# A hybrid attention layer on eight cores: the order of the query slots, the spread of the compressed chain and of the norms

## Chip, cores and metric

The kernel runs on all eight cores of one Trainium2 chip. Each pair of cores holds one of the four sequences; of its 32 query tiles of 128 rows one core takes the even and the other the odd ones (16 "slots" each), while both project keys and values for all 4096 positions. The metric is device microseconds of the slowest core. Engines: PE (matmuls), DVE, ACT and POOL (elementwise work), SP (issues most DMAs).

## The reference, cut to what matters

```python
h = rms_norm(x, g_attn); z = h @ w_in
o_fox = fox_attention(...)               # 8 heads, causal, decay exp(c_q - c_k)
# native sparse attention, 8 heads in 2 key groups, per query block of 128:
p_cmp = masked_softmax(q @ kc + bias)    # 255 compressed keys
o_cmp = p_cmp @ vc
imp   = sum over heads of p_cmp @ overlap
imp   = where(forced, 1e4, where(valid, imp, -1))
sel   = top_k(imp, 16)                   # 16 of 64 blocks of 64 keys
o_slc = softmax(q @ k[sel] + bias) @ v[sel]
o_win = softmax over the last 512 keys
o_nsa = sum of gates * (o_cmp, o_slc, o_win)
x = x + (sig(g_a) * (o_fox @ w_fox) + sig(g_b) * (o_nsa @ w_nsa)) @ w_out
x = x + relu(rms_norm(x) @ w_ff1)**2 @ w_ff2
return rms_norm(x)
```

For the first 1024 positions there are at most 16 valid blocks, so all of them are selected.

## The kernel before

**Projection.** Eight groups of four tiles of x. A tile is loaded by SP into one of two buffers (`xts`, L562), normed on ACT (`norm_act`: square with sum L940, two small steps, scaled copy L946), turned by eight PE transposes (`tr_a`, L959) and copied with its gain by DVE (`norm_dve`, L1322). Per group PE first makes the values of each tile (two results of eight matmuls, the "value part"), then sixteen groups of eight matmuls for keys and queries (n = 0 to 15, four PSUM banks in turn; n from 8 on has half the columns) and one for gates. ACT and DVE share the evacuations (L825, L829; L1360, L1364); n = 4 and 5 need two swaps on ACT (L819, L820) and one long operation on DVE (L1352). In the value part, each tile j is preceded on ACT by the norm of tile j+2, and followed on PE by its turning. POOL stores the own tiles of h and the queries to DRAM.

**Attention.** `slot_order()` writes one list of steps, and each engine walks through that list and emits its own part, so the list is the program order of all engines. A slot g has three branches: fox over 2g+2 key tiles, window over up to 6, selected over 2g+2. One key tile of a branch is a *unit*: scores by PE (`qk`) into one of two PSUM pairs, one exp of 128x1024 on ACT (L858), for fox a scaling of V (`vp`; even tiles DVE L1409, odd ones POOL L738), for the window and the last selected tiles a multiplication (`pm`; POOL L747, DVE L1418, L1421), and four units later the product with V on PE (`pv`). After a branch, `fin` closes it: ACT (L864) and DVE (L1427) copy the sums from PSUM to `EV`, DVE divides (L1430 to L1443), POOL adds the branches (`sum`, L758, L764). PE then turns the slot's outputs (`o_tr`) and DVE copies them (`o_out`, L1517).

The *compressed chain* of a slot (`cmp_steps`) yields, for each of two key groups, scores (`c_qk`), exps (`c_exp`, L875), sums (`c_sum`), the accumulation over heads for the ranking (`c_acc`, L1461, L1464), a turn (`c_tr`), its copy (`c_eT`, L1498), the product (`c_pv`) and its scaling (`c_on`); then the ranking (`c_imp`, `c_top`) and its turn into rows of QA that switch blocks off (`c_pn`, `c_pno`). A `None` in it is a pause. `branch()` advances it by `pace` steps per unit. The chain of slot g+1 runs within slot g, behind the tail (outputs) of slot g-1, at 66 steps over the slot's units, and what is left is emitted at the end of the slot. Chain, tail and ranking share PSUM bank 6. Slots run from 0 to 15.

**Merge and MLP** follow, with the weights that POOL converts to bf16 during the attention (`wg` steps, three conversions each).

## Time and profile before

| | |
|---|---|
| runs shown (3) | median 1999.62 us (1994.11 to 2002.34) |
| profiled execution | 1997.36 us, span 1995.8 us on its slowest core |
| spans of the eight cores | 1983.2 to 1995.8 us |
| busy | PE 1663.2, ACT 993.5, DVE 881.9, PEld 926.6, POOL 466.5 us |

Busy time is the sum over the whole span; the stages have different limits, so it is read by stretch. The projection ends near 376 us, the attention runs from 406 to 1274 us, merge and MLP from there. An entry of the waits names the waiting engine and line, then what released it.

### The profile page before, as it was taken

Reading aid. Unit: us, or ns where it says so; the run is one execution under the profiler, and the core shown is the slowest. Engines: PE = TensorE matmul, PEld = TensorE weight load, DVE = VectorE, ACT = ScalarE, POOL = GpSimd, SP = SyncE. Lnnn points to the kernel's source line nnn. Section 1 sums busy time; section 2 is a strip of 40 time slices with the busy share of each in tenths; the row PEclk is TensorE's granted clock in tenths of the full one; section 3 lists DMA queues with packets and bytes.
Section 4 is the critical chain, followed back from the end, with each engine's and each line's share of the span. In section 5 each row is a group of like instructions: output and inputs, shape, how many; then the busy total and the mean of one; then the engine's idle time right before and its main releaser. Section 6 shows DMA issues by size and latency. Waiting matters only on the chain.

```text
span 1995.8 us, 41430 instructions; the slowest of 8 cores (1983.2 to 1995.8 us)
## 1 busy us (share of the span) xinstructions
PE 1663.2 (83%) x14656; PEld 926.6 (46%) x14656; DVE 881.9 (44%) x1624; ACT 993.5 (50%) x1590; POOL 466.5 (23%) x456
## 2 busy tenths in 40 slices
PE   6788999846666677888878888799999999999897
PEld 3444555623343444555555545444444444444343
DVE  1333433356666676666655555123234042151322
ACT  3344453134455688889989889624223042140221
POOL 3000001123433445444445245022210000000000
PEclk9899999855577899889988989899999999999998
DMA  9932223963222212211222022521036447346252
GB/s 177 189 96 75 64 86 70 153 83 60 40 40 40 40 40 40 40 19 30 41 33 31 18 33 73 158 68 53 1 95 189 139 144 220 101 146 212 98 157 106
DMA packets 132395, 174.55 MB, mean 87 GB/s; under 512 B 42905, under 2 KB 99489, under 8 KB 131267
## 3 DMA queue, kind: packets, MB, share of 16 engines
q1 hardware_dynamic: 113300, 122.33, 21.0%
q0 software_dynamic: 18896, 49.56, 15.6%
q8 instruction: 125, 2.05, 0.4%
q14 instruction: 74, 0.61, 0.1%
HBM read 191.47 MB, written 46.70 MB: 119 GB/s over the span
## 4 chain that ended last, share of the span: by engine, by line
PE 57%; ACT 16%; DVE 10%; issue 10%; DMA 4%; SPq 1%; POOL 1%; DVEq 1%; ACTq 0%; POOLq 0%
PE pair L950 55%; ACT arena L858 11%; DMA arena<-xf 2%; ACT arena L875 1%; ACT arena L940 1%; DVE arena L1418 1%; DVE arena L1464 1%; DVE arena L1409 1%; ACT arena L946 1%; DMA out<-arena 1%; DVE arena L1498 1%; SPq L626 1%; DMA arena<-ohc 0%; POOL arena L764 0%; ACT arena L924 0%
## 5 line engine op out<-in xcount | busy, mean ns | idle before, releaser
L950 PE MATMUL pair<-arena 128*128 128x65 bf16 (+10 forms) x13936 | 1618.5, 279 | 238.3 <-DVE arena L1498 47.7
L950 PEld LDWEIGHTS pair<-arena 128*128 128x128 bf16 (+2 forms) x13936 | 878.9, 103 | 946.1 <-issue 413.4
L858 ACT ACTIVATE arena<-pair 128x1024 bf16<-128x1024 f32 x634 | 619.2, 1030 | 177.4 <-PE pair L950 173.0
L896 ACT ACTIVATE arena<-pair 128x512 f32<-128x512 f32 x128 | 76.0, 597 | 313.4 <-PE pair L950 310.4
L738 POOL TENSOR_TENSOR arena<-arena 128x520 bf16<-128x520 bf16 x136 | 163.8, 1213 | 287.8 <-PE pair L950 276.2
L1409 DVE TENSOR_TENSOR arena<-arena 128x520 bf16<-128x520 bf16 x136 | 132.3, 999 | 51.2 <-PE pair L950 51.2
L1568 DVE SCALAR_TENSOR_TENSOR arena<-pair,arena 128x512 bf16<-128x512 f32 x128 | 88.0, 690 | 120.1 <-ACT arena L896 120.1
L747 POOL TENSOR_TENSOR arena<-arena 128x512 bf16<-128x512 bf16 x90 | 112.5, 1273 | 21.7 <-ACT arena L858 21.3
L1538 DVE TENSOR_TENSOR arena<-pair,arena 128x512 f32<-128x512 f32 x32 | 20.6, 686 | 199.8 <-PE pair L950 199.8
L768 POOL TENSOR_SCALAR arena<-arena 128x1024 bf16<-128x1024 f32 x16 | 17.9, 1117 | 302.6 <-ACT arena L915 302.6
L1322 DVE TENSOR_TENSOR arena<-pair,arena 128x1024 bf16<-128x1024 bf16 x32 | 39.1, 1224 | 105.1 <-PE pair L959 97.2
L1551 DVE TENSOR_TENSOR arena<-pair,arena 128x512 f32<-128x512 f32 x32 | 22.1, 692 | 118.5 <-PE pair L950 118.5
L774 POOL TENSOR_TENSOR arena<-arena 128x512 bf16<-128x512 f32 x32 | 40.4, 1264 | 145.2 <-DVE arena L1554 145.2
L1418 DVE TENSOR_TENSOR arena<-arena 128x512 bf16<-128x512 bf16 x90 | 60.9, 697 | 16.0 <-ACT arena L858 15.8
L1421 DVE TENSOR_TENSOR arena<-arena 128x1024 bf16<-128x1024 bf16 x47 | 34.3, 738 | 70.7 <-ACT arena L858 70.7
L884 ACT ACTIVATE arena<-pair 128x512 f32<-128x512 f32 x32 | 19.1, 597 | 92.1 <-PE pair L950 92.0
L718 POOL DMA_DIRECT2D q_own<-arena x8 | 4.5, 559 | 245.6 <-ACT arena L831 245.6
L1464 DVE SCALAR_TENSOR_TENSOR arena<-arena 128x15 f32<-128x15 f32 (+15 forms) x96 | 53.4, 556 | 8.9 <-DVE arena L1461 0.2
L924 ACT ACTIVATE arena<-arena 128x1024 f32<-128x1024 f32 x16 | 16.8, 1052 | 81.0 <-DVE arena L1538 50.9
L1352 DVE SCALAR_TENSOR_TENSOR arena<-pair,arena 128x512 bf16<-128x512 f32 x16 | 39.9, 2495 | 38.2 <-ACT arena L820 38.2
L825 ACT ACTIVATE arena<-pair 128x512 bf16<-128x512 f32 x24 | 14.3, 597 | 64.4 <-PE pair L950 64.4
L940 ACT ACTIVATE arena<-arena 128x1024 bf16<-128x1024 f32 x32 | 33.7, 1053 | 23.3 <-DMA arena<-xf 14.6
(138 smaller groups left out, 955.9 us busy)
## 6 DMA issues: line engine op xcount, KB each, us to landing
arena<-wf_bf SPq DMA_DIRECT2D x256, 128.0 KB, 3.3
arena<-wf_bf SPq DMA_DIRECT2D x128, 256.0 KB, 4.2
arena<-xf SPq DMA_DIRECT2D x32, 512.0 KB, 4.5
wf_bf<-wf POOLq DMA_DIRECT2D x32, 512.0 KB, 12.0
arena<-xo SPq DMA_DIRECT2D x16, 512.0 KB, 5.1
out<-arena SPq DMA_DIRECT2D x16, 512.0 KB, 2.8
h_own<-arena POOLq DMA_DIRECT2D x8, 512.0 KB, 6.7
q_own<-arena POOLq DMA_DIRECT2D x8, 512.0 KB, 3.1
```

What stands on the lines that cost most here:

```text
L738: e.tensor_tensor(VPs[j % 4], VF[:, j, :, :], wv, ALU.mult).then_inc(*e_vpP.up((g, j)))
L747: e.tensor_tensor(P3[:, 0:4, :], P3[:, 0:4, :], EBW[:, j - 2 * g + 4, 0:4, :], ALU.mult).then_inc(*e_pmP.up(u))
L774: e.tensor_tensor(MT[:, c, tsl], t1, t2, ALU.add).then_inc(*f_mt.up((stl, c)))
L858: e.activation(Pts[n % 5], scores(u)[:, :], AF.Exp, scale=SCALE).then_inc(*e_ex.up(u))
L896: e.activation(sqr[n % 2], bank(2 + ffc % 4)[:, 0:512], AF.Square).then_inc(*g_sq.up(n))
L940: e.activation(xns[b], xts[b], AF.Square, accum_out=sss[b]).then_inc(*a_step.up(("a0", j)))
L950: return e.matmul(o, lhsT, rhs, start=first, stop=last, skip_group_check=True)
L1352: v.scalar_tensor_tensor(dst, o.rearrange("p (b l) -> p b l", l=16), c01[:, 0:1], swp.rearrange("p (b l) -> p b l", l=16), ALU.mult, ALU.a ...
L1409: v.tensor_tensor(VPs[j % 4], VF[:, j, :, :], wv, ALU.mult).then_inc(*e_vpD.up((g, j)))
L1418: v.tensor_tensor(P3[:, 4:8, :], P3[:, 4:8, :], EBW[:, j - 2 * g + 4, 4:8, :], ALU.mult).then_inc(*e_pmD.up(u))
L1464: i_ = v.scalar_tensor_tensor(ac, sb[:, r, 0:ncol], cs, ac, ALU.mult, ALU.add)
L1568: v.scalar_tensor_tensor(ATt[:, ffc, :], bank(2 + ffc % 4)[:, 0:512], 0.0, sqr[n % 2], ALU.is_gt, ALU.mult).then_inc(*g_at.up(n))
```

## The change

It does four things. (1) Slots run in the order 7, 8, 6, 9, 5, 10, 4, 11, 3, 12, 2, 13, 1, 14, 0, 15; buffers go by place in that order. (2) The chain of the next slot starts with the selected branch of the running one and goes on through the next slot's fox and window; the rest is emitted before its selected branch. Outputs are emitted apart from the chain when bank 6 is free. (3) Slots 0 to 3, where all blocks are selected, leave out accumulation, ranking and its turn; the rows of QA are cleared ahead (four memsets before the stage, and `c_zero` at slot 3). (4) Norms in the projection: one in the value part, three among the key and query groups (after n = 1, 4, 7 on ACT, n = 4, 7, 11 on PE, n = 4, 6, 10 on DVE). `c_pv` uses only the rows that exist.

```diff
+ALL_SELECTED = 4
+SEQ = (7, 8, 6, 9, 5, 10, 4, 11, 3, 12, 2, 13, 1, 14, 0, 15)
+CHAIN = (42, 56)
 def slot_order():
+        if d[1][0] == "sum" and d[1][2] == "slc" and (tails or out6[0]):
+            continue
+    def outputs():
+        if tails and tails[0][0] <= at[0] and not in6[0] and not out6[0]:
+            _, g = tails.pop(0)
+            out6[0] = True
+            yield ("o_tr", g)
+            later(2, ("o_out", g))
+    def bank6(step):
+        while out6[0]:
+            yield None
+        in6[0] = True
+        yield step
     def cmp_steps(g):
+        ranked = g >= ALL_SELECTED
         for grp in range(2):
-            yield ("c_qk", g, grp, 0)
+            yield from bank6(("c_qk", g, grp, 0))
...
-            yield ("c_acc", g, grp, 0)
-            yield None
-            yield ("c_acc", g, grp, 1)
+            if ranked:
+                yield ("c_acc", g, grp, 0)
+                yield None
+                yield ("c_acc", g, grp, 1)
...
+    def paced(g, n_units):
+        return cmp_steps(g), [CHAIN[g >= ALL_SELECTED] / (0.88 * n_units), 0.0]
+    chain, pace = paced(SEQ[0], len(fox) + len(win))
-    for g in range(16):
+    for p, g in enumerate(SEQ):
+        yield from branch(g, "fox", fox, chain, pace)
...
+        yield from branch(g, "win", win, chain, pace)
...
+        for step in chain:
+            if step is not None:
+                yield step
+            else:
+                yield from ready(("o_out",))
+        if p < 15:
+            nf, nw, _ = units_of(SEQ[p + 1])
+            chain, pace = paced(SEQ[p + 1], len(slc) + len(nf) + len(nw))
+        yield from branch(g, "slc", slc, chain, pace)
 def act(e):
-                if j + 2 < 32:
-                    norm_act(e, j + 2)
+                if tt == 0:
+                    norm_act(e, j + 3)
...
+                if stl < 7 and n in (1, 4, 7):
+                    norm_act(e, stl * 4 + 4 + n // 3)
 def pe(e):
-                if j + 2 < 32:
+                if tt == 1:
                     tr_a(j + 2)
...
+                if stl < 7 and n in (4, 7, 11):
+                    tr_a(stl * 4 + 4 + (n - 3) // 4)
 def dve(v):
+                if stl < 7 and n in (4, 6, 10):
+                    norm_dve(stl * 4 + 4 + n // 5)
...
+        for b in range(2):
+            v.memset(QA[b][64:128, 0:4, :], 0.0)
+            v.memset(QA[b][0:64, 4:8, :], 0.0)
```

Three places show how instructions move; all are on ACT. In the changed kernel L914 is the exp of a unit (L858 before), L933 that of the chain (L875), L920 the closing's copy (L864), L907 the weights of fox (L851), L998 to L1004 the norm (L940 to L946), L879 a key evacuation (L825), L873 and L874 the swaps (L819, L820); L831 and L800 are gates and value evacuations before.

The first is the projection. Before, from the end of one group into the next value part:

```order
L831 ACTIVATE arena<-pair1 128x48
L940 ACTIVATE arena<-arena 128x1024
L942 ACTIVATE arena<-arena 128x1
L944 ACTIVATE arena<-arena 128x1
L946 ACTIVATE arena<-arena 128x1024
L800 ACTIVATE arena<-pair0 128x8x64
L940 ACTIVATE arena<-arena 128x1024
L942 ACTIVATE arena<-arena 128x1
L944 ACTIVATE arena<-arena 128x1
L946 ACTIVATE arena<-arena 128x1024
L800 ACTIVATE arena<-pair2 128x8x64
```

In the change, in the key part:

```order
L879 ACTIVATE arena<-pair1 128x512
L998 ACTIVATE arena<-arena 128x1024
L1000 ACTIVATE arena<-arena 128x1
L1002 ACTIVATE arena<-arena 128x1
L1004 ACTIVATE arena<-arena 128x1024
L879 ACTIVATE arena<-pair2 128x512
L873 ACTIVATE arena<-pair1,arena 128x2x128
L874 ACTIVATE arena<-pair1,arena 128x2x128
L998 ACTIVATE arena<-arena 128x1024
L1000 ACTIVATE arena<-arena 128x1
L1002 ACTIVATE arena<-arena 128x1
L1004 ACTIVATE arena<-arena 128x1024
```

Norms stood one ahead of each value evacuation; now one stands between the first two key evacuations and one between the swaps of n = 4 and those of n = 5.

The second is the start of the attention. Before (slot 0):

```order
L851 ACTIVATE arena<-arena 128x16
L858 ACTIVATE arena<-pair0 128x1024
L875 ACTIVATE arena<-pair3 128x15 x4
L858 ACTIVATE arena<-pair1 128x1024
L858 ACTIVATE arena<-pair0 128x1024
L875 ACTIVATE arena<-pair3 128x15 x4
L858 ACTIVATE arena<-pair1 128x1024
L851 ACTIVATE arena<-arena 128x32
L858 ACTIVATE arena<-pair0 128x1024
L875 ACTIVATE arena<-pair3 128x31 x8
L858 ACTIVATE arena<-pair1 128x1024
```

In the change (slot 7):

```order
L907 ACTIVATE arena<-arena 128x128
L914 ACTIVATE arena<-pair0 128x1024
L914 ACTIVATE arena<-pair1 128x1024
L933 ACTIVATE arena<-pair3 128x127 x4
L914 ACTIVATE arena<-pair0 128x1024
L914 ACTIVATE arena<-pair1 128x1024
L914 ACTIVATE arena<-pair0 128x1024
L914 ACTIVATE arena<-pair1 128x1024
L914 ACTIVATE arena<-pair0 128x1024
L914 ACTIVATE arena<-pair1 128x1024
L933 ACTIVATE arena<-pair3 128x127 x2
```

The chain's exps (pair3) stood after every first to third exp of a unit; now six exps of units stand between its first four and the next ones.

The third is slot 0 itself. Before, with two exps of units between closings:

```order
L858 ACTIVATE arena<-pair1 128x1024
L864 ACTIVATE arena<-pair2 128x260
L858 ACTIVATE arena<-pair0 128x1024
L858 ACTIVATE arena<-pair1 128x1024
L864 ACTIVATE arena<-pair2 128x260
L858 ACTIVATE arena<-pair0 128x1024
L858 ACTIVATE arena<-pair1 128x1024
L864 ACTIVATE arena<-pair2 128x260
L858 ACTIVATE arena<-pair0 128x1024
```

In the change, where slot 0 stands between 14 and 15:

```order
L920 ACTIVATE arena<-pair2 128x260
L907 ACTIVATE arena<-arena 128x256
L914 ACTIVATE arena<-pair0 128x1024
L914 ACTIVATE arena<-pair1 128x1024
L933 ACTIVATE arena<-pair3 128x255 x2
L920 ACTIVATE arena<-pair2 128x260
L914 ACTIVATE arena<-pair0 128x1024
L933 ACTIVATE arena<-pair3 128x255 x2
L914 ACTIVATE arena<-pair1 128x1024
L920 ACTIVATE arena<-pair2 128x260
```

The closings of slot 14's selected branch and of slot 0's fox and window stand here within ten rows, as they did in slot 0 before, and the exps of the chain of slot 15 now stand among them.

## Rows read from the trace of the kernel before

Columns of the windows: stretch in us, its length, then busy us and (instructions) of PE, PEld, DVE, ACT and POOL, the granted clock, the DMA engines' share and GB/s.

**Rows 1.** page, part 2: granted TensorE clock in tenths, 40 slices of 49.9 us

```profile
PEclk9899999855577899889988989899999999999998
```

**Rows 2.** windows, by stage: projection, slots 0 to 6, 7 to 15, merge and MLP

```profile
37.00:376.00 339.00, 290.30 (x1908) 170.53 (x1908) 132.41 (x233) 138.71 (x276) 28.25 (x36) 0.95 0.47 104
...
406.00:713.00 307.00, 190.68 (x2267) 114.33 (x2268) 197.47 (x462) 168.07 (x305) 114.51 (x119) 0.67 0.31 49
713.00:1274.00 561.00, 457.01 (x6797) 296.78 (x6793) 324.84 (x605) 495.08 (x650) 247.95 (x218) 0.91 0.23 40
1274.00:1996.00 722.00, 683.17 (x3224) 310.89 (x3221) 214.75 (x295) 175.57 (x331) 59.50 (x49) 0.97 0.42 126
```

**Rows 3.** windows, by slot: 0, 3, 7, 14 and 15 (columns as above)

```profile
406.00:444.00 38.00, 16.60 (x150) 9.24 (x150) 20.23 (x74) 11.21 (x42) 7.65 (x14) 0.50 0.68 96
525.00:568.00 43.00, 27.61 (x332) 16.67 (x330) 26.31 (x64) 24.64 (x43) 16.64 (x17) 0.70 0.26 46
713.00:760.00 47.00, 36.90 (x565) 23.61 (x562) 34.17 (x69) 40.07 (x60) 23.41 (x21) 0.93 0.21 42
1128.00:1203.00 75.00, 60.59 (x925) 39.43 (x923) 42.24 (x76) 67.56 (x88) 31.92 (x28) 0.93 0.21 27
1203.00:1274.00 71.00, 59.31 (x909) 38.18 (x910) 28.47 (x40) 67.17 (x73) 27.56 (x22) 0.95 0.30 91
```

**Rows 4.** groups of instructions by line and form, all of the attention

```profile
L858 ACT ACTIVATE arena<-pair 128x1024 bf16<-128x1024 f32 x634 | 619.2, 1030 | 177.4 <-PE pair L950 173.0
```

**Rows 5.** groups by line, slots 7 to 14: the compressed chain

```profile
L1464 DVE SCALAR_TENSOR_TENSOR arena<-arena 128x143 f32<-128x143 f32 (+7 forms) x48 | 24.9, 519 | 4.1
...
L875 ACT ACTIVATE arena<-pair 128x143 f32<-128x143 f32 (+7 forms) x64 | 21.0, 349 | 0.0
...
L875 ACT ACTIVATION_READ_ACCUMULATOR arena<-pair 128x1 f32 x64 | 14.3, 223 | 0.0
```

**Rows 6.** waits, slots 0 to 6: us in total, times, longest

```profile
ACT arena L858 <- PE pair L950: 110.9, 62, 13.3
...
PE pair L950 <- DVE arena L1498: 41.2, 16, 6.4
```

**Rows 7.** waits, slots 7 to 14

```profile
PE pair L950 <- DVE arena L1517: 8.5, 8, 2.1
```

**Rows 8.** timeline in slot 6's closing: start, duration, engine, line, operation, idle before

```profile
716.03 0.43 DVE L1427 COPY arena<-pair 128x260 f32<-128x260 f32 x1 [0.89 <-PE pair L950]
...
718.10 0.69 DVE L1443 TENSOR_TENSOR arena<-arena 128x512 f32<-128x512 f32 x1 [0.17 <-DVE arena L1439]
```

**Rows 9.** waits, projection

```profile
PE pair L959 <- ACT arena L946: 25.6, 23, 4.9
...
ACT arena L940 <- DMA arena<-xf: 14.6, 6, 4.9
...
PE pair L950 <- DVE arena L1352: 8.4, 7, 1.2
...
PE pair L950 <- issue: 6.4, 1, 6.4
```

**Rows 10.** timeline, the projection's fourth group of tiles

```profile
196.47 0.60 ACT L825 ACTIVATE arena<-pair 128x512 bf16<-128x512 f32 x1 [4.01 <-PE pair L950]
...
199.93 0.60 ACT L825 ACTIVATE arena<-pair 128x512 bf16<-128x512 f32 x1 [2.86 <-PE pair L950]
...
206.18 2.49 DVE L1352 SCALAR_TENSOR_TENSOR arena<-pair,arena 128x512 bf16<-128x512 f32 x1 [1.04 <-ACT arena L820]
...
216.06 1.06 ACT L940 ACTIVATE arena<-arena 128x1024 bf16<-128x1024 f32 x1
...
217.99 1.15 ACT L946 ACTIVATE arena<-arena 128x1024 bf16<-128x1024 f32 x1
```

**Rows 11.** timeline, the projection's second group: tile 8 on DVE

```profile
108.12 1.23 DVE L1322 TENSOR_TENSOR arena<-pair,arena 128x1024 bf16<-128x1024 bf16 x1 [7.57 <-DMA h_own<-arena]
```

**Rows 12.** timeline, end of the compression

```profile
404.49 0.91 DVE L1388 MEMSET arena<- 128x1024 bf16 x1 [0.26 <-issue]
```

276 lines of the change are left out of this document (142 added, 134 removed).

## The prediction

> **What bounds the kernel now.** I read the stages first. [rows 1] is the granted TensorE clock over forty slices: it is high, falls to the lower of its two levels (0.5 is 1.2 GHz of 2.4) in slices 8 to 10 and climbs back over four more. [rows 2] puts numbers on that. The projection takes 339 us with PE busy for 290; slots 0 to 6 of the attention take 307 us, at a mean clock of 0.67, with PE busy 191 and ACT 168; slots 7 to 15 take 561 us at 0.91, with ACT busy 495 (88%); merge and MLP take 722 us with PE busy 683. So the last stage is bound by PE, slots 7 to 15 nearly by ACT, and slots 0 to 6 by nothing: every engine is idle for over a third of them.
>
> A unit is one key tile of one branch; it costs one exp of 128x1024 on ACT, 634 in all at 0.98 us of ACT each (619.2/634, [rows 4]). A slot has 4g+4 units for fox and selected and up to 6 for the window: 6, 12, 18, 22, then 4 more each time, to 70 in slot 15. Slots 0 to 6 hold 148 units, slots 7 to 15 hold 486. That is 2.07 us a unit before 713 us and 1.15 after it. The reason is in [rows 6]: in the early stretch ACT waits 110.9 us for PE's scores, and PE in turn 41.2 us for one step of the compressed chain (the copy of the turned weights, L1498). A chain of nearly fixed length hangs on each slot, and a small slot has too few units to cover it. At slot 0, PE is busy for 16.6 of 38 us and its clock stays at 0.50; at slot 7, busy for 36.9 of 47, it has 0.93 [rows 3].
>
> **The change, term by term.** *Attention.* The order 7, 8, 6, 9, 5, ... 0, 15 with the chain of the next slot begun at the selected branch gives each of 15 chains 34 to 40 units, about what slot 7 has now; only the first chain has just 22 (slot 7's own fox and window). What does a slot cost with such cover? Slot 7 takes 47 us for 38 units and its chain, slot 14 takes 75 us for 66 [rows 3]: (75-47)/(66-38) = 1.00 us a unit, and 47-38 = 9 us for chain, three closings and window. (Slot 15, with no chain to run, takes 71 us for 70 units, which agrees with the slope.)
> - All units and chains at that price: 634 x 1.00 + 16 x 9 = 778 us.
> - The slots between 7 and 14 ran the wide chains 8 to 15. Chains 0 to 7 have half the columns or fewer, one block to turn, and 0 to 3 lose their accumulation and ranking. The accumulation alone is 48 instructions for 24.9 us in eight chains, and the compressed exps 21.0 us [rows 5]. I take 6 us for a narrow chain: 8 x (6-9) = -24 us. Bounds: 0 and -8 x 9.
> - Now the turned output of the slot before and the next chain's first matmuls follow each other on bank 6, and PE waits 8.5 us for it in eight slots [rows 7]. In the new table the chain starts while no output is due. 16 x 1.06 = -17 us; bounds 0 and -17.
> - The first slot squeezes its chain into 22 units at nearly three steps a unit. The nearest row is slot 3: 22 units with a whole chain in 43 us, though at a clock of 0.70 [rows 3]. Between 22 (nothing) and 43 (all of it) I take 34, that is +12.
> - Slots 0 to 3 close three branches within 6 to 22 units. One closing runs on DVE from 716.03 to 718.79, 2.8 us [rows 8]; three in the six units of slot 0 are 8.4 us where its units take 6, and POOL's sums wait behind them. For the four slots together +8; bounds 0 and, if they keep slot 3's 43/22 = 1.95 us a unit, 58 x 0.95 = +55.
> - Ranking dropped in four slots: on DVE, which is idle for a third of this stage, nothing further. The clearing of four halves of QA ahead of the stage is on the path: the memset of 128x1024 takes 0.91 [rows 12], so four of half that are 1.8 us. Loads of q and of the ranking mask sit on SP behind a scores matmul two slots back, some 8 units ahead of need at the tightest (slot 14): nothing.
>
> Sum: 778 - 24 - 17 + 12 + 8 = 757 us, where 307 + 561 = 868 stand: **-111 us**.
>
> *The clock in this sum.* The price of a unit is read at 0.93, so it supposes that the clock stays up. At the low level PE's share of a unit is what counts: 457/486 = 0.94 us at 0.91, so 1.71 us at 0.50. By the rows the stage is entered low, at 0.50, and were the whole first slot run there it would cost 38 x (1.71-1.19) = 20 us more (1.19 being what a unit averages in my sum, 757/634). I count none of it apart from the +12. The Trainium skill (TensorE: Matmul & The Clock Gate, "What's actually happening") states that the low level is the default and that activity releases it; the trace agrees, 0.50 where PE is busy 44% of the time and 0.93 where it is 79%. By that rule the dense first slot frees itself, but the section "HAM oscillation" also says that waits between bursts throttle it again: that is the last rival below.
>
> *Projection.* Norms are four at a time in the part on values now, and PE's turning matmuls wait 25.6 us for them in 23 waits, with 6.4 more in one wait that has no releaser in the profile [rows 9]; 14.6 us of this is ACT itself waiting for rows of x. After the change one norm stands in that part and three among the sixteen key and query groups, with the turns of PE and the copies of DVE. All 32 us can go. What takes their place: a norm is 3.1 us of ACT (216.06 to 219.14, [rows 10]) put in front of evacuations. Worked over one such part, with 1.73 us for a group of keys (the evacuations two groups apart start at 196.47 and 199.93, [rows 10]), the worst place is group 5: its two swaps come behind the norm that follows group 4, 12.8 us into the part, DVE's 2.49 us behind them end at about 16.2, and the matmuls that reuse the bank are ready at 15.9. With DVE's own norm copies a further half microsecond goes. That is about 1 us a part, and PE's wait at the same place is now 8.4 us in seven parts [rows 9]: a draw. Two early waits stay: tile 8 can't be written before the store of h has landed at 108.1 [rows 11], and norm 6 will find its x late while DMA is full. I take 32 kept as 30 and, with restarts at the low clock gone (+2), the memsets (-1.8): **-30 us**. Bounds: -5 (evacuations held 3 us a part) and -45 (every microsecond of PE's 49 idle but four).
>
> *Cover that could go.* Weight conversions are issued at each slot's start by POOL; the last three now come some 70 units ahead of the end, and their loads are still behind slot 15's fox. Merge and MLP: unchanged, 722 us.
>
> The profiled execution took 1997.4 us (span 1995.8), 2 us under the median of the runs shown. 1997.4 - 111 - 30 = **1856 us**, which I give for the median as well.
>
> **Rivals.**
> 1. *Small slots stay bound by their closings.* Single buffers (the copied sums, the window's output) tie the closings of slots 0 to 3 to POOL's sums and to the slot before; PE stands behind them in order. For it: 2.8 us each on DVE, three in six units. Against it: in slot 0 now the waits are the chain's [rows 6]. Time: +55 instead of +8, so 1856 + 47 = 1903.
> 2. *The spread norms don't pay*: ACT's evacuations become what PE waits for, as much as it waited for norms, or the late rows of x hold ACT in front of them. Then the projection gains nothing: 1886.
> 3. *More than I count*: chain costs only ACT's part. Then 634 x 1.01 (slot 15's pace) + 16 x 4 (exps of the chain, 21.0 us and 14.3 for their reads in eight, [rows 5]) = 704, and 1997.4 - 164 - 30 = 1803; about half of that step is likelier, 1828.
> 4. *Slower*: in the attention, waits of the chain spread over all slots thin out PE's work everywhere, the clock that fell only in slots 0 to 3 now falls throughout, and PE at 1.71 us a unit is the bound: 634 x 1.71 = 1084 us, 1997.4 + 216 - 30 = 2183. It needs the low level for more than 270 of the 634 units (141 us at 0.52 each) to eat the gain. For it: the stage is entered at 0.50, and the early slots stayed there for 76 us or more. Against it: a PE that is the bound is busy, and busy stretches have 0.93. The Trainium skill's section on oscillation, named above, describes such a loop; the trace of slots 7 to 15 doesn't show one.
>
> **How the numbers follow.** Forecast 0.60, rival 1 0.14, rival 2 0.08, rival 3 0.14, rival 4 0.04. The predicted time is the forecast's, 1856. The fast end takes in half of rival 3 with the projection's best bound (1828 - 15 = 1813), the slow end rival 1 with 10 us of rival 2: 1913. About one in six lies outside. A measurement of this kernel tells half a per cent, 10 us, from no change. Forecast and rivals 1 to 3 are all faster by more than that: 0.95; both halves failing at once leaves 0.02 for no change, and rival 4, less a mild form of it, 0.03 for slower.
>
> **What would show it.** Right: the stretch of 634 exps takes 740 to 775 us, no slot above 1.3 us a unit but the first and slot 0, clock 0.85 or more throughout, ACT busy near 88%; PE's waits for the norms (L946) almost gone and the projection some 30 us shorter. Wrong: a slot at 2 us a unit or a clock of 0.5 after the first slot (rivals 1, 4); PE waiting for ACT's evacuations in the projection (rival 2); the stage under 725 us (rival 3). If merge and MLP differ from 722 us by over 5, I have missed a link.

## The result: 0.976 of the time before, a third of what was forecast

The changed kernel takes **1951.3 us** (median of 4 runs) against 1999.2 for the kernel before beside it (4 runs); the ratio is **0.976**, 95% interval 0.973 to 0.979. Forecast was 1856 with a range from 1813 to 1913, so the sign held and the size did not: 48 us gained, 143 expected. (Some executions here and below, one of these four among them, were disturbed as a whole; the ratios and the times in what follows leave them out, which puts the changed kernel at 1950.3.)

The profiled execution took 1949.6 us with a span of 1948.0. Page, part 2, of the changed kernel, the clock over 40 slices, beside [rows 1]:

```profile
PEclk9899999678888686979897978899999999999998
```

The dip to 0.5 in slices 8 to 10 is gone, but the whole attention now swings between 0.6 and 0.9. Windows of the changed kernel by stage: projection, slots 7, 8, 6 and 9, the rest of the attention, merge and MLP (columns as in [rows 2]):

```profile
37.00:375.00 338.00, 299.87 (x2328) 190.32 (x2328) 142.92 (x253) 144.68 (x288) 30.47 (x41) 0.94 0.54 116
375.00:589.00 214.00, 171.07 (x2267) 108.06 (x2267) 130.05 (x276) 167.21 (x254) 92.69 (x89) 0.82 0.24 44
589.00:1230.00 641.00, 500.58 (x6771) 320.55 (x6769) 356.41 (x695) 493.18 (x699) 260.61 (x245) 0.82 0.23 44
1230.00:1948.00 718.00, 681.07 (x3224) 310.36 (x3220) 214.70 (x295) 175.82 (x331) 59.45 (x49) 0.98 0.40 127
```

The attention starts at 374.7 us, not 408.0, as forecast. It then takes 855 us where 866 stood and 757 were forecast. Merge and MLP are as they were (718 and 722). So the whole miss is in one stage. Its 634 exps, told apart by slot and branch (from the start of a branch's first exp to that of the next branch), say where:

| | before, us | after, us |
|---|---|---|
| slots 0 to 6, all branches (148 units) | 305 | 214 |
| slots 7 to 15, fox (216 units) | 249 | 327 |
| slots 7 to 15, window (54) | 71 | 57 |
| slots 7 to 15, selected (216) | 241 | 257 |

The small slots gained 91 us, and the forget-gate (fox) branches of the big ones lost 78 of them again. Windows of the changed kernel: fox and selected branch of slot 11, then of slot 15:

```profile
737.00:777.00 40.00, 33.72 (x443) 23.17 (x439) 24.26 (x51) 25.93 (x35) 14.57 (x15) 0.57 0.15 22
783.00:811.00 28.00, 23.23 (x289) 14.13 (x286) 10.32 (x21) 24.59 (x42) 6.98 (x8) 0.94 0.09 19
1140.00:1189.00 49.00, 34.78 (x571) 24.87 (x568) 32.17 (x66) 33.05 (x46) 20.81 (x19) 0.73 0.01 2
1195.00:1230.00 35.00, 29.18 (x341) 17.44 (x341) 7.22 (x12) 31.54 (x34) 4.48 (x4) 0.90 0.51 163
```

Fox of slot 11 has 24 units and takes 1.65 us for each, at a clock of 0.57; its selected branch, as many units, 1.18 at 0.94. ACT, which sets the pace at 1.0 us a unit where nothing else does, is idle for a third of fox. Waits of the changed kernel in the attention (us in total, times, longest):

```profile
ACT arena L914 <- PE pair L1008: 186.9, 128, 5.7
...
PE pair L1008 <- DVE arena L1490: 32.8, 35, 5.7
PE pair L1229 <- DVE arena L1552: 19.3, 9, 5.1
...
PE pair L1215 <- DVE arena L1586: 8.0, 4, 3.4
...
PE pair L1008 <- DVE arena L1586: 4.7, 2, 3.8
...
PE pair L1229 <- DVE arena L1586: 3.6, 2, 2.0
```

L914 is the exp (L858 before), L1490 DVE's closing copy, L1552 the end of the ranking, L1586 the turned output's copy. ACT waits 187 us for scores, no less than the 173 of the kernel before [rows 4].

### The profile page after: what moved, and what is told of

Same layout as the page of the kernel before. It is cut to its first block, busy times and chain, and to the rows that moved or that the text cites. A ratio compares the mean times of both kernels' runs of the same rounds, so it can differ in the third digit from the quotient of the medians.

```text
span 1948.0 us, 41223 instructions; the slowest of 8 cores (1936.0 to 1948.0 us)
## 1 busy us (share of the span) xinstructions
PE 1673.0 (86%) x14652; PEld 942.8 (48%) x14652; DVE 847.5 (44%) x1534; ACT 991.5 (51%) x1590; POOL 459.0 (24%) x456
## 4 chain that ended last, share of the span: by engine, by line
PE 63%; ACT 12%; DVE 10%; issue 9%; DMA 3%; SPq 1%; DVEq 1%; ACTq 0%; POOL 0%; POOLq 0%
PE pair L1008 62%; ACT arena L914 9%; DVE arena L1481 2%; ACT arena L933 1%; DMA arena<-xf 1%; DVE arena L1472 1%; DVE arena L1527 1%; DVE arena L1524 1%; PE pair L1017 1%; DMA out<-arena 1%; ACT arena L920 1%; DMA arena<-ohc 1%; SPq L679 1%; ACT arena L982 0%; DVE arena L1532 0%
## 5 line engine op out<-in xcount | busy, mean ns | idle before, releaser
L1008 PE MATMUL pair<-arena 128*128 128x65 bf16 (+11 forms) x13936 | 1632.9, 281 | 197.0 <-ACT arena L914 44.2
L1008 PEld LDWEIGHTS pair<-arena 128*128 128x128 bf16 (+3 forms) x13936 | 893.8, 104 | 908.8 <-issue 376.0
L914 ACT ACTIVATE arena<-pair 128x1024 bf16<-128x1024 f32 x634 | 624.5, 1034 | 192.4 <-PE pair L1008 186.9
L791 POOL TENSOR_TENSOR arena<-arena 128x520 bf16<-128x520 bf16 x136 | 154.4, 1138 | 215.0 <-PE pair L1008 214.6
L1472 DVE TENSOR_TENSOR arena<-arena 128x520 bf16<-128x520 bf16 x136 | 107.0, 792 | 55.5 <-PE pair L1008 53.4
L800 POOL TENSOR_TENSOR arena<-arena 128x512 bf16<-128x512 bf16 x90 | 115.1, 1306 | 39.1 <-ACT arena L914 39.0
L1481 DVE TENSOR_TENSOR arena<-arena 128x512 bf16<-128x512 bf16 x90 | 75.9, 883 | 30.0 <-ACT arena L914 30.0
L807 POOL CAST arena<-arena 128x508 bf16<-128x508 f32 (+15 forms) x32 | 20.4, 637 | 182.2 <-ACT arena L933 182.2
L1490 DVE COPY arena<-pair 128x260 f32<-128x260 f32 x48 | 20.5, 426 | 62.8 <-PE pair L1008 62.8
L998 ACT ACTIVATE arena<-arena 128x1024 bf16<-128x1024 f32 x32 | 33.7, 1053 | 23.1 <-DMA arena<-xf 15.7
```

Source lines behind the costliest of these rows:

```text
L791: e.tensor_tensor(VPs[j % 4], VF[:, j, :, :], wv, ALU.mult).then_inc(*e_vpP.up((g, j)))
L800: e.tensor_tensor(P3[:, 0:4, :], P3[:, 0:4, :], EBW[:, j - 2 * g + 4, 0:4, :], ALU.mult).then_inc(*e_pmP.up(u))
L914: e.activation(Pts[n % 5], scores(u)[:, :], AF.Exp, scale=SCALE).then_inc(*e_ex.up(u))
L998: e.activation(xns[b], xts[b], AF.Square, accum_out=sss[b]).then_inc(*a_step.up(("a0", j)))
L1008: return e.matmul(o, lhsT, rhs, start=first, stop=last, skip_group_check=True)
L1472: v.tensor_tensor(VPs[j % 4], VF[:, j, :, :], wv, ALU.mult).then_inc(*e_vpD.up((g, j)))
```

## The experiments

The theories are numbered as they came up: 1 to 3 with the ascending order, 4 with the pace, 5 with the lapped chain, 6 with the last run. In short they say that fox is slow because (1) closings of small slots beside a wide chain stop PE and lower its clock, (2) many chain steps fall on each unit, (4) work stands in order on DVE, (5) the serial chain is long, (6) the ranking holds DVE as one block; theory 3 says that the turns of small and big slots are what the change gains by.

Attention below is the time from the start of the first of the 634 exps to the end of the last, median of the eight cores of the profiled run; a change of some 5 us in it is read with care, since cores of one run differ by up to 15, and by 26 in the run with the weighting on POOL. The kernel before has 870 by this measure, the changed one 855.

| kernel | us, median | ratio to before (95%) | attention, us |
|---|---|---|---|
| changed kernel | 1950.3 | 0.976 (0.973, 0.979) | 855 |
| before, norms spread | 1961.0 | 0.981 (0.979, 0.983) | 869 |
| ascending slots | 1944.3 | 0.972 (0.970, 0.974) | 847 |
| more PE work in fox | 1959.5 | 0.980 (0.978, 0.983) | 866 |
| both closing copies on ACT | 1958.1 | 0.979 (0.977, 0.982) | 858 |
| steps over the whole way | 1935.1 | 0.966 (0.960, 0.972) | 840 |
| no slot ranked | 1883.5 | 0.940 (0.932, 0.949) | 784 |
| no compressed branch | 1803.1 | 0.900 (0.892, 0.908) | 699 |
| value weighting on POOL | 1990.5 | 0.995 (0.992, 0.998) | 895 |
| ascending, whole way | 1934.7 | 0.966 (0.964, 0.968) | 839 |
| whole way, mask late | 1930.7 | 0.965 (0.963, 0.967) | 827 |
| whole way, closings first | 1971.4 | 0.985 (0.982, 0.987) | 873 |
| ranking's arithmetic light | 1897.8 | 0.948 (0.946, 0.950) | 804 |
| mask late, sums on POOL | 1921.3 | 0.961 (0.956, 0.966) | 822 |
| mask late, closing product on POOL | 1929.7 | 0.965 (0.960, 0.969) | 835 |
| top 16 searched twice | 1977.3 | 0.988 (0.982, 0.994) | 881 |
| both on POOL | 1933.8 | 0.966 (0.960, 0.972) | 838 |
| halves of the chain lapped | 1922.3 | 0.962 (0.959, 0.965) | 825 |
| ranking in six steps | 1921.9 | 0.962 (0.959, 0.964) | 828 |

### The parts, the order, the clock, the closing copy

**Norms alone.** The kernel before with this part of the diff:

```
-                if j + 2 < 32:
-                    norm_act(e, j + 2)
+                if tt == 0:
+                    norm_act(e, j + 3)
...
+                if stl < 7 and n in (1, 4, 7):
+                    norm_act(e, stl * 4 + 4 + n // 3)
...
```

> The kernel before with the norms spread as in the change and nothing else. Both theories of the attention stage expect the projection to end about 33 us earlier, as it does in the profile after (374.7 against 408.0 us), and the rest to stay: 1966 us, within 1960 to 1973. If part of those 33 us were given back by the first attention slots (PE comes to them with another clock, the loads of q come later against it), it is 1975 to 1990.

The ratio of 0.981 is 37 us: three quarters of what the change gains comes from the norms. The attention's whole rearrangement is worth the other 11 to 14 us.

**Order undone.**

```
-SEQ = (7, 8, 6, 9, 5, 10, 4, 11, 3, 12, 2, 13, 1, 14, 0, 15)
+SEQ = tuple(range(16))
...
```

> The changed kernel with its slots in ascending order 0 to 15: the scheduler, the compressed branch from one selected branch to the next, the dropped ranking and the spread norms stay, only small and big slots by turns are undone. Theory 1 (the closings of a small slot and a wide chain together stop PE in the forget-gate branch of the big slot that follows, TensorE's clock falls, and that branch then runs PE-bound at 1.4 to 1.65 us per unit): the forget-gate branches of slots 8 to 15 come back to 1.0 to 1.25 us per unit, slots 0 to 6 stay slow, attention takes 810 to 840 us against 855, the kernel 1905 to 1935 us. Theory 2 (it is the density of chain steps that sets the rate, wherever they stand): the big slots gain, since their chain has 60 units instead of 40, and the small ones lose as much, attention within 845 to 875 us, the kernel 1940 to 1970. Theory 3 (the turns themselves are what the change gains by): slower than the changed kernel, 1970 to 2000.

1944.3 us, a little faster than the turns, and 847 us of attention: theory 2's ranges, 9 and 7 us outside theory 1's. Fox of slot 15 goes at 1.04 us a unit in place of 1.55, of slot 11 at 1.23 in place of 1.65; slots 0 to 3 take 127 us in place of 87. What the big slots win the small ones lose. Theory 3 is out.

**More work for PE.**

```
+                    mm(e, S[:, 0:512], identb, KS0[:, 0:512], True, True)
                     edge = j >= 2 * g
```

> The changed kernel with one more matmul of 512 columns on TensorE ahead of the scores of each of the 272 forget-gate units; its result is overwritten at once. Theory 1, if the added work leaves the clock as it is: fox branches are bound by PE at the low clock, so 272 x 0.2 to 0.43 us come on top, 2000 to 2060 us. Theory 1, if the added work keeps the clock up: the fox units go at 1.2 to 1.3 us instead of 1.5, 1890 to 1940 us. Theory 2 (PE waits for the chain and the closings on DVE, and its own clock is of no matter): the added work hides in PE's waits, 1945 to 1975 us.

Windows of this kernel, fox of slots 11 and 15:

```profile
737.00:776.00 39.00, 33.17 (x463) 19.76 (x462) 24.11 (x52) 25.36 (x34) 13.62 (x15) 0.82 0.09 17
1146.00:1196.00 50.00, 39.78 (x614) 24.80 (x614) 32.94 (x67) 34.06 (x47) 22.94 (x21) 0.86 0.01 2
```

The clock in these branches went from 0.57 and 0.73 to 0.82 and 0.86, and each took as long as before (38.8 and 39.6 us, 50.0 and 49.7). In slot 15 PE was busy 5.0 us longer for 0.3 us of time, so PE is not the bound there; in slot 11 its busy time stayed as well (33.2 and 33.7 us), and that branch alone does not tell. The time, 1959.5, is theory 2's; neither of theory 1's two came, and it falls as far as it rests on the clock.

**Closing copy on ACT.**

```
+                e.activation(EV[:, 0:4, :], bank(4)[:, 0:260].rearrange("p (h d) -> p h d", h=4), AF.Copy).then_inc(*e_ev.up((g, ph)))
...
-                v.tensor_copy(EV[:, 0:4, :], bank(4)[:, 0:260].rearrange("p (h d) -> p h d", h=4)).then_inc(*e_ev.up((g, ph)))
```

> The changed kernel with the closing copy of bank 4 moved from DVE to ACT, so that both closing copies stand behind each other on ACT; what DVE works out of them stays. Theory 1: the waits of PE on DVE's closing copy (32.8 us in 35) go, ACT gets 48 x 0.42 = 20 us more, which is not on the path where PE binds; the clock in the fox branches rises from 0.63 to 0.75 towards 0.9, 1900 to 1935 us. Rival: PE waits for ACT's copy instead, since that one waits until DVE's last multiplication of the closing before has left the one buffer, and ACT's exps wait behind it: 1945 to 1975 us.

The rival came: no gain. PE's 32.8 us on DVE's copy are gone, but its waits for ACT's copy rose from 14.5 to 34.7 us. The kernel without any compressed branch, below, keeps 32.6 us of waits for DVE's copy, so they are not what the chain adds.

### What the compressed branch costs

**Pace.**

```
-        return cmp_steps(g), [CHAIN[g >= ALL_SELECTED] / (0.88 * n_units), 0.0]
+        return cmp_steps(g), [CHAIN[g >= ALL_SELECTED] / (1.0 * n_units), 0.0]
```

> The changed kernel with the compressed branch spread over all the units up to the end of the next window branch, not over 0.88 of them: 1.4 steps to a unit in place of 1.6, and the six window units, which now go at 1.0 us without a step, get their share. Theory 2 (the rate of a unit follows from the steps laid on it; in the ascending order the forget-gate branches ran at 1.04, 1.13, 1.23, 1.28, 1.47 and 1.60 us for 0.93, 1.06 to 1.14, 1.22, 1.33, 1.59 and 2.0 steps): the forget-gate branches of the big slots fall from 1.5 to 1.3, the window units rise to 1.2, attention 825 to 845 us against 855, the kernel 1922 to 1943. Theory 4 (what counts is the work of the chain and of the closings, which waits in order on DVE, however it is laid out): within 8 us of the changed kernel, 1943 to 1959.

1935.1: 15 us faster than the changed kernel, inside theory 2's range and below theory 4's. Fox of slots 10 to 14 falls from 1.42-1.65 us a unit to 1.27-1.39, their window rises from 1.0 to 1.5-1.6.

**No ranking; no compressed branch.** The first sets the limit of ranked slots out of reach, the second empties the chain as well.

```
-ALL_SELECTED = 4
+ALL_SELECTED = 16
...
     def cmp_steps(g):
+        return
...
```

> The changed kernel with no slot ranked: the importance sums, the two top-16 searches and the mask of the selected blocks are left out in all 16 slots, so every block is selected, and each chain has 42 steps, not 56. Theory 2: 1.2 steps to a unit in the big forget-gate branches, which then go at 1.2 in place of 1.5 us; 12 x 33 x 0.3 = 119 us less, attention 730 to 760 us. Theory 4: what goes is the ranking's wait on PE (19.3 us) and at most its part of DVE's time; attention 800 to 835 us.

> The changed kernel with the compressed branch left out altogether: scores, exponentials, sums, ranking and values of it; its addend in the output is zero and every block is selected. Closings, outputs, windows and the weighting of the values stay. Theory 2: all units go at 1.0 us except around the closings, 634 + 48 x 1.0 to 1.5, attention 680 to 710 us, forget-gate branches of the big slots at 1.0 to 1.1. Theory 1 (the closings of small slots by themselves stop PE and drop its clock): the branches that follow a small slot stay above 1.2 us per unit, attention 730 to 780 us.

784 us lies between the two theories' ranges; 699 is theory 2's. The waits of ACT for scores, first without ranking, then without any compressed branch:

```profile
ACT arena L912 <- PE pair L1006: 121.3, 120, 5.8
```

```profile
ACT arena L912 <- PE pair L1006: 69.6, 76, 5.6
```

Against 699 us the ranking is 71 and the rest of the chain 85. ACT's waits fall with them from 187 to 121 to 70 us, and its busy time from 660 to 659 to 622. So of the 85 us 37 are ACT's own work and the rest waits, and the ranking is nearly all waits. Without the chain fox of slot 11 goes at 0.97 us a unit though it too follows a small slot: the closings alone don't do it, and with the two runs above theory 1 is out.

**Weighting on POOL.**

```
-            elif kind == "vp" and s[2] % 2 == 1:
+            elif kind == "vp":
...
```

> The changed kernel with the weighting of the values in the forget-gate units (one operation of 520 columns for each of 272 units, by turns on DVE and POOL) all on POOL: DVE gets rid of 136 x 0.69 = 94 us, POOL gets 136 x 1.05 = 143 us more on the 354 that it has. Theory 4 (steps of the chain and closings queue in order on DVE, of whose work these 94 us are a part): the forget-gate branches of big slots fall towards 1.3 us, attention 815 to 840 us, the kernel 1910 to 1938. Theory 2 in its plain form (hops between engines set the rate, not the length of DVE's queue): within 10 us of the changed kernel, 1941 to 1961. Rival: POOL, at 1.05 us for each and with the chain's cast between, holds the values back: slower, 1965 to 2000.

The rival came: 40 us of attention lost. The weightings that left DVE were 94 us, but its busy time in the attention fell by 3 only (487 to 484). Fox of the big slots stays at 1.35 to 1.6 (329 us in slots 7 to 15, 327 before the edit); on the profiled cores their window branches lost 36 us (57 to 93) and slots 0 to 6 another 16. Timeline of this kernel at the start of slot 14's window (L790 is a weighting, L1479 and L799 are window products):

```profile
1127.92 1.06 POOL L790 TENSOR_TENSOR arena<-arena 128x520 bf16<-128x520 bf16 x1
1128.21 6.58 DVE L1479 TENSOR_TENSOR arena<-arena 128x512 bf16<-128x512 bf16 x1 [4.72 <-ACT arena L912]
...
1128.94 5.57 POOL L799 TENSOR_TENSOR arena<-arena 128x512 bf16<-128x512 bf16 x5
```

DVE's product, which elsewhere takes 0.42 us, stands until six POOL operations in a row are through (1134.51) and ends at 1134.79. Ten window branches of this core have one such product of over 6 us, 65 us in all; the changed kernel has one.

**Pace in the ascending order; mask later; closings first.** The first is the two edits above taken together. The other two, on the kernel with the steps over the whole way, are these, one each:

```
-            for _ in range(5):
+            for _ in range(9):
                 yield None
             yield from bank6(("c_pn", g))
...
-CHAIN = (42, 56)
+CHAIN = (42, 60)
...
             later(4, ("pv", g, ph, j, ti))
+            yield from ready(("pv", "fin"))
             yield from ready(("pm", "vp"))
```

> The ascending order (1944 us) with the steps spread over the whole way to the end of the next window branch, as in the run that did this to the changed kernel (1935 us). Theory 2: the density of the late slots, already 0.93 to 1.1, falls to 0.82 to 0.95 and gives little; that of slots 4 to 10 falls from 1.3 to 2.5 steps by an eighth and gives some 10 us: 1930 to 1940 us. If the spreading were worth the same 16 us whatever the density, 1922 to 1930. Theory 4 (only the amount of work on DVE counts): 1940 to 1948.

> The changed kernel, steps spread over the whole way, and the turning of the mask on PE four steps further behind the ranking (9 empty steps in place of 5, 60 steps in a chain). Theory 2 in the form that PE, in order, stands before a step whose input is not there (19.3 us before the turned mask, up to 5.1 us at a time): these waits go, 1918 to 1930 us against 1935. Rival: the chain gets denser by 60/56 and the selected branch waits for its mask instead, 1932 to 1942.

> The changed kernel, steps spread over the whole way, with the last values and the closing of a branch issued ahead of the window products, the weighting of values and the chain's steps of the same unit, so that DVE comes to its closing copy sooner. PE's waits for that copy were 32.8 us in the changed kernel and 32.6 us in the kernel without any compressed branch, so they are a cost of its own, whatever the chain does. If DVE's queue ahead of the copy makes them: 1915 to 1930 us against 1935. Rival: DVE now stands before the copy until PE is through with the values, and the products behind it come late: 1935 to 1955.

1934.7, 1930.7 and 1971.4. The first is 10 us better than its base, as theory 2 had it and theory 4 had not. The second lies between its two ranges, 4 us better in time and 13 in the attention. The third is worse by more than its rival expected: DVE, in order, now stands before the copy (113 us of waits for PE, 71 with the same pace alone).

### DVE's time, the path, and where the work is done

**Ranking light, and search twice.**

```
-                        i_ = v.scalar_tensor_tensor(ac, sb[:, r, 0:ncol], cs, ac, ALU.mult, ALU.add)
+                        i_ = v.scalar_tensor_tensor(ac[:, 0:1], sb[:, r, 0:1], cs, ac[:, 0:1], ALU.mult, ALU.add)
...
-                v.max(m8[:, 0:8], imp[:, grp, :]).then_inc(*v_step.up(("m0", *s)))
...
```

```
+                for n in range(2):
+                    v.max(m8[:, 0:8], imp[:, grp, :]).then_inc(*v_step.up(("m0", n, *s)))
...
```

> The changed kernel with every step, hop between engines and wait of the chain kept, but most of the ranking's arithmetic left out: the eight sums of importance of a chain on one column in place of up to 255, one addition in place of four operations, and no search for the top 16, so that every block is selected. Without the ranking's steps the kernel took 1883 us against 1951. Theory 4 (DVE's time in order): most of these 68 us come from its operations, 1885 to 1910 us. Theory 2 (steps and hops): most of them stay, 1930 to 1950.

> The changed kernel (1951 us) with the four operations of each search for the top 16 done twice over: 24 x 0.75 = 18 us more of DVE, with the gaps between them some 24, and no step, hop or wait between engines added. Theory 4, one for one: 1967 to 1977 us. Theory 2 (steps and hops alone): 1946 to 1957 us.

The groups of the sums on DVE, first in the changed kernel, then with the light ranking:

```profile
L1527 DVE SCALAR_TENSOR_TENSOR arena<-arena 128x127 f32<-128x127 f32 (+11 forms) x72 | 35.6, 494 | 7.3 <-DVE arena L1527 0.5
...
L1524 DVE TENSOR_SCALAR arena<-arena 128x127 f32<-128x127 f32 (+11 forms) x24 | 19.8, 826 | 0.0
```

```profile
L1529 DVE SCALAR_TENSOR_TENSOR arena<-arena 128x1 f32<-128x1 f32 x72 | 30.5, 423 | 7.0
...
L1526 DVE TENSOR_SCALAR arena<-arena 128x1 f32<-128x1 f32 x24 | 4.9, 202 | 0.0
```

By such groups the light ranking takes 53 us off DVE (sums 55.4 to 35.4, the four operations behind them 26.4 to 4.9, searches 24.4 to 13.4); the attention is 51 us shorter. The half that is left, with its steps, is worth less: the run without any ranking takes the other 54 us off as well and is only 20 us shorter still (784). In the changed kernel the ranking stands on DVE almost without a break; its first and last operation in slot 15, timeline:

```profile
1178.92 0.67 DVE L1532 TENSOR_REDUCE arena<-arena 128x128 f32<-128x512 f32 x1
...
1183.47 0.25 DVE L1552 TENSOR_SCALAR arena<-arena 128x64 bf16<-128x64 f32 x1
```

That way is 70 us in the twelve ranked slots; with the doubled search it is 96, and the attention is 26 us longer (the ratio went from 0.976 to 0.988). Both results are theory 4's numbers, the second at the edge of its range; steps and hops were the same in both.

**Off DVE, onto POOL.** The sums of importance (c_acc) and the last product of a closing (fin), each now in POOL's loop over the order:

```
+            elif kind == "c_acc":
...
+                    e.tensor_tensor(sb[:, :, 0:ncol], sb[:, :, 0:ncol], wl, ALU.mult).then_inc(*k_acc.up((g, grp, 0)))
...
+                    e.tensor_tensor(sb[:, 0:2, 0:ncol], sb[:, 0:2, 0:ncol], sb[:, 2:4, 0:ncol], ALU.add).then_inc(*k_acc.up((g, grp, 1)))
...
+                    e.tensor_tensor(accp[:, grp, 1:1 + ncol], sb[:, 0, 0:ncol], sb[:, 1, 0:ncol], ALU.add).then_inc(*k_acc.up((g, grp, 3)))
```

```
+            elif kind == "fin":
...
+                    e.tensor_tensor(ons if ph == "slc" else onw, EV[:, :, 0:64], coef.rearrange("p (h o) -> p h o", o=1).broadcast_to([128, 8, 64]),
+                                    ALU.mult).then_inc(*e_fin.up((g, ph)))
```

> The kernel with the late mask (1930.7 us), and the sums of importance of each chain moved from DVE (55.4 us in 96 operations in the changed kernel) to POOL, there as one product and two additions for each group of four heads. Theory 4 in the form that the last run gave it (in the big forget-gate branches DVE's work in order lies on the path one for one: 53 us less of DVE, 54 us less of time): 1878 to 1900 us. Rival: POOL is now what the chain waits for, since it comes to these sums behind its share of the value weighting (1.14 us each): 1925 to 1950 us.

> The kernel with the late mask (1930.7 us), and the last multiplication of each closing (48 of 0.7 to 1.1 us on DVE, 40.7 us in all) moved to POOL. Theory 4, one for one: 1890 to 1905 us. Rival: the one buffer of the closing is given back later, since POOL comes to it behind its products, and both closing copies, on which PE waits, come later: 1930 to 1965 us.

> Both moves to POOL at once. Theory 4, one for one, as long as POOL (354 us busy of 855, now some 500) is not the bound: 1845 to 1880 us. Rival, POOL's own order holds the chain and the closings: above 1930 us, and above the slower of the two moves alone.

Against the 827 us of their base: 822, 835, 838, far from theory 4's numbers each time. The same kind of work that costs one for one when it is put on DVE gives next to nothing back when it is moved to POOL, so theory 4, as a statement on DVE alone, falls too. Groups of instructions on DVE, the weighting of values, first with the sums on DVE, then with the sums on POOL:

```profile
L1472 DVE TENSOR_TENSOR arena<-arena 128x520 bf16<-128x520 bf16 x136 | 109.3, 814 | 53.9 <-PE pair L1008 51.7 <-ACT arena L907 1.8
```

```profile
L1485 DVE TENSOR_TENSOR arena<-arena 128x520 bf16<-128x520 bf16 x135 | 135.2, 1014 | 54.8 <-PE pair L1021 54.5
```

The 136 weightings grew from 814 to 1014 ns apiece, untouched by the edit. Windows of both kernels over the attention (first late mask, then sums on POOL):

```profile
373.00:1205.00 832.00, 654.59 (x9042) 421.51 (x9039) 497.13 (x971) 662.73 (x954) 352.85 (x337) 0.85 0.23 45
```

```profile
373.00:1200.00 827.00, 655.30 (x9024) 420.30 (x9024) 475.73 (x875) 659.92 (x950) 434.17 (x405) 0.84 0.24 45
```

Some 58 us of sums (38.0 and 19.9 by the same view) left DVE, and DVE's busy time fell by 21; POOL's rose by 81. Of the 58 us that DVE was rid of, 37 came back as longer operations, 26 of them in these weightings.

**Path shortened; ranking spread.** The lapped chain issues the second group's scores before the first group's values and ranks beside the second group's values; the last kernel cuts the ranking's three steps into six.

```
+        yield ("c_eT", g, 0)
...
+        yield from bank6(("c_qk", g, 1, 0))
...
+        yield ("c_pv", g, 0)
...
-            yield ("c_imp", g)
-            yield None
...
+            for half in range(2):
+                yield ("c_imp", g, half)
+                yield None
```

> The changed kernel with the steps spread over the whole way and the two halves of a compressed branch lapped: the second group's first scores are issued once bank 6 is free again, ahead of the first group's values, and the ranking starts as soon as its sums are there, beside the second group's turning and values, not behind them. No operation is left out or moved to another engine; 38 empty steps stand in a chain in place of 49. Theory 5 (the chains follow each other one at a time, and the length of the serial path is what a slot takes: 585 us of chains and 224 us between them in the changed kernel; 54 us of DVE operations taken from the ranking's path gave 54 us, 41 to 55 us of DVE operations taken off beside it gave 0 to 5): some 8 to 10 us less for each of 12 ranked chains and 5 for the others, of which the spreading alone gave 16: 1850 to 1895 us. Theory 2 or 4 (the same operations in fewer units only make the queues denser): 1915 to 1945 us.

> The kernel with the sums of importance on POOL (1925 us), and the ranking's operations on DVE laid in six steps in place of three (two additions or products, or half a search, to a step); the operations, the number of steps in the chain and the place of the turned mask stay. Theory 6 (in the changed kernel the ranking stands on DVE as one run of 4.8 to 6.8 us in each of 12 slots, 70 us in all, with closings, products and weighted values queued behind it; that run costs its length: half of it in, 23.6 us for 24 us; most of it out, 51 to 54 us; work moved off DVE elsewhere gave 0 to 5): queued work now gets in between, and 25 to 50 us go: 1875 to 1900 us. Rival (the length of the ranking's way from the last sum to the mask, not the block on DVE): no gain, 1918 to 1932 us.

825 and 828 us, 1922.3 and 1921.9 for the kernel: the first 14 us of attention under the run with the same pace (840) and level with the late mask, far from theory 5's 1850 to 1895; the second no better than its base (822) and far from theory 6's. The way from the ranking's first operation to its last is 88 us in the lapped kernel (76 with the same pace alone) and 95 in the last one (79 in its base), near the 96 of the doubled search, which cost 26 us. What separates them is work, not way: lapping and cutting add none. Where the 14 us of the lapped kernel come from was not taken apart.

## Why the prediction was wrong

**Projection, -30: right.** 33 us, and 34 by the median of the cores. PE's 23 waits for the norms [rows 9] are one, behind a late tile of x, as said. Waits of the changed kernel in the projection:

```profile
PE pair L1017 <- ACT arena L1004: 14.8, 1, 14.8
```

```profile
ACT arena L998 <- DMA arena<-xf: 15.7, 1, 15.7
```

**The first slot, +12: right.** Its 22 units took 33.2 us; 34 was taken. **Merge and MLP: unchanged**, as said. **Small closings, +8: too little, inside the bounds.** Slots 0 to 3 took 87 us for 58 units, 29 over 1.00 a unit, with what the chains cost there included.

**Bank 6, -17: not earned.** PE still waits 16.3 us for the output's copy, now ahead of turned weights and masks too (the three rows with L1586 above; 8.5 in slots 7 to 14 before, [rows 7]).

**The failed step is the price of a chain under 38 units, the 9 us in "634 x 1.00 + 16 x 9".** From the first compressed exp of one chain to that of the next, chains 8 to 14 have 40 units each and take 407 us in seven, 18.2 us over 1.00 a unit; chains 0 to 6 have 260 units together and take 320 us, 8.5 over. Forecast were 9 and 6. The eight wide ones are 8 x 9.2 = 74 us of the 98 missed, the narrow ones 20; these spans hold the waits at bank 6 and the closings of small slots as well, so the misses above are not to be added. The 9 us came from slots 7 and 14 [rows 3]: slot 7 carries chain 8 (143 columns, not 255) under 38 units, slot 14 a full chain under 66, and no row had a full chain under 40. But width is not all of it: by the same measure chain 8 itself cost 8.1 us over 1.00 a unit before (38 units) and costs 13.1 now (40), and chain 14 went from 9.3 (62 units) to 21.5 (41). I had counted cover in units, as if a unit of fox covered as much as one of the selected branch.

**What stands in its place, as far as shown.** The chain costs 156 us (855 to 699): 37 of ACT's work, 71 ranking, 48 other waits. Work on DVE cost its length twice (51 for 53, 26 for a way 25 longer), work moved from DVE to POOL gives next to nothing back, 272 more matmuls cost 9 us. That points to something that DVE and POOL share, and the durations show one such thing. Groups of DVE's instructions in the changed kernel:

```profile
L1472 DVE TENSOR_TENSOR arena<-arena 128x520 bf16<-128x520 bf16 x136 | 107.0, 792 | 55.5 <-PE pair L1008 53.4 <-ACT arena L907 1.8
...
L1516 DVE TENSOR_TENSOR arena<-arena 128x4 f32<-128x4 f32 x32 | 21.6, 674 | 3.9 <-DVE arena L1514 0.7
L1490 DVE COPY arena<-pair 128x260 f32<-128x260 f32 x47 | 20.0, 426 | 62.1 <-PE pair L1008 62.1
...
L1502 DVE TENSOR_TENSOR arena<-arena 128x8 f32<-128x8 f32 x31 | 5.3, 170 | 3.2
```

A product of 8 columns takes 170 ns, one of 4 columns 674. In 30 of its 32 cases POOL is at work when it starts. Over the stage, from the single instructions: this product takes 164 ns when POOL is idle at its start (2 times) and 708 when it is not; the weighting (L1472) takes 695 ns in the mean when POOL is idle at its start (103 times) and 1106 when it is not (32); the copy from PSUM (L1490) 426 and 427. The timeline of the changed kernel at the start of slot 15 (start, duration, idle before) shows one case of each, and what it does to PE:

```profile
1142.63 1.49 POOL L791 TENSOR_TENSOR arena<-arena 128x520 bf16<-128x520 bf16 x1
1143.13 1.54 DVE L1472 TENSOR_TENSOR arena<-arena 128x520 bf16<-128x520 bf16 x1
1144.60 0.42 DVE L1490 COPY arena<-pair 128x260 f32<-128x260 f32 x1
...
1145.16 1.70 PE L1008 MATMUL pair<-arena 128*128 128x65 bf16 x24 [3.98 <-DVE arena L1490]
...
1146.95 1.26 POOL L811 TENSOR_TENSOR arena<-arena 128x512 f32<-128x512 f32 x1 [2.83 <-DVE arena L1506]
...
1147.27 0.96 DVE L1516 TENSOR_TENSOR arena<-arena 128x4 f32<-128x4 f32 x1
...
1148.15 0.69 DVE L1472 TENSOR_TENSOR arena<-arena 128x520 bf16<-128x520 bf16 x1
```

DVE's weighting stands until POOL's ends at 1144.12 and half a microsecond longer; the 4-column product ends when POOL's product does (1148.23 and 1148.21); the closing copy comes late, and PE waits 3.98 us. The Trainium skill (SBUF — State Buffer, "SBUF: two separate sides") states that VectorE and GpSimd share one pair of SBUF ports as an exclusive lock, held for a whole instruction; the trace agrees, with 695 against 1106 ns. The Trainium skill (Perfetto Trace Analysis, "Optimizing Scalar/DVE Operations") adds that moving work between the two might therefore not help, and the three runs that did so bear it out (822, 835, 838 us against 827).

A fox unit needs one weighting, by turns 0.69 us of DVE and 1.05 of POOL: 0.87 us of the pair for a unit of 1.0 us. Taken together (either engine at work, from the spans of their instructions), the pair is busy 40.6 of 49.7 us in fox of slot 15, and 32.8 of 36.4 in the same branch without any chain; in the selected branches of slots 8, 11, 14 and 15 it is busy for 24 to 52% of the time. So fox had little room for a chain, and the selected branch had. The kernel before let a wide chain run through all three branches of the slot before; the change laid it on fox of a big slot.

The pair's time is not the whole price, though. Over fox of slots 8 to 15 (medians of the cores, DMA issues left out) the chain adds 97 us (207 to 304), the pair is at work for 61 more (183 to 244), and for 36 more neither engine works (25 to 60). Over the attention the pair's time falls by 66 us without the ranking (71 of time) and by 39 with the light one (51), and rises by 18 with the doubled search (26) and by 39 with weighting on POOL (40); but the sums, the closing products and both on POOL add 17, 20 and 41 us of it for -5, 8 and 11 of time.

**What is shown and what is argued.** Shown: the sizes of the parts; that a higher clock on PE, another place for the closing copy and a ranking in smaller pieces bring no time back; that DVE work put on the chain or taken from it cost its length in two runs; and that operations of DVE wait for POOL's. Argued from these: that the shared port is why fox pays for the chain; by the numbers just given it can be the larger part of the price and is not all of it. The run that would settle it, the chain laid on selected branches alone, was not made. Nor was it taken apart how much of the 71 us of ranking is the pair's time and how much PE's waits, in order, for its results.

**The rivals.** Rival 1 put the closings' price on small slots; there it was 29 us over 1.00 a unit at most, chains included, and not 55. Rivals 2 and 3 wanted a projection that gains nothing and a stage under 725 us; the projection gained 33 us, and the stage takes 855. Rival 4 in a mild form looks like the result, clocks of 0.57 to 0.83 in fox of slots 8 to 15, but in the run with more PE work the time did not follow the clock. The Trainium skill (TensorE: Matmul & The Clock Gate, "HAM oscillation") describes waits between bursts that throttle PE; the trace shows such a swing, and lifting it to 0.82 gave no time back here. Of the signs named for "right" the stage's time, the clock of 0.85 throughout and ACT's 88% (77 measured) failed, and nine slots besides the first and slot 0 passed 1.3 us a unit. Of those for "wrong" a clock of 0.5 appeared in stretches (0.50 from 742 to 762 us, in fox of slot 11); no slot reached 2 us a unit.

## What to carry to other kernels

Cover is not a number of units: a chain hides under units that leave its engines free, which fox did not, so read DVE and POOL by branch, and together, before laying work on one of them. A price read off one slot holds for that work under that cover; look for a row that has both as they will be. When a change moves time from one place to another, leave the moved work out once: the floor (699 us here) and the two parts above it (85 and 71) say more than any list of waits.

The fastest versions tried that compute the whole layer are three, level with each other: the changed kernel with its steps over the whole way, a later mask and the sums of importance on POOL, with the ranking in three steps or in six, and the one with the halves of the chain lapped. They take 1921.3, 1921.9 and 1922.3 us, 0.961 to 0.962 of the kernel before beside each, 28 to 29 us under the changed kernel. In the first two most of that is the pace and the later mask (20 us).

## What the chip showed that I had not expected

A DVE product of 4 columns took 0.96 us while POOL was at work, and one of 512 columns 6.58 us, through six POOL operations in a row; copies from PSUM, reciprocals and searches kept their durations (427, 203, 228 ns) whether POOL worked or not. And one more matmul in every fox unit, 272 in all, cost 9 us in 1950: the granted clock rose from 0.57 to 0.82 in fox of slot 11, so that PE did more work there in the same time.
